# Dilated attention: one fused VectorE operation per head for mask, scaling and maximum

## The chip, the core and the metric

The kernel runs on one core of a Trainium2 chip. A core has five engines that each run their own instructions in order and wait for one another through semaphores: TensorE (PE) multiplies matrices into PSUM, VectorE (DVE) and ScalarE (ACT) work element by element, GpSimd (POOL) and SyncE (SP) here mostly start transfers. The metric is the device time of one execution, in microseconds (us). A trace of one profiled execution tells when each instruction ran.

## The reference, cut to what matters

The reference is one decoder layer: an input projection, dilated sliding-window attention, gated linear attention, a small cross attention and a mixture of experts. The change is in the dilated attention of the 4096-token prompt, which computes, for each of three groups (window, dilation) and each block of 128 queries with its own and the previous block of keys:

```python
s = jnp.einsum('brnqhd,brnkhd->brnhqk', qs, ks) * A_SCALE      # 8 heads, 128 queries x 256 keys
valid = (band[None] & has_key)[None, None, :, None]
s = jnp.where(valid, s, -jnp.inf)
m = jnp.max(s, axis=-1, keepdims=True)
p = jnp.exp(s - m)
l = jnp.sum(p, axis=-1, keepdims=True)
o = jnp.einsum('brnhqk,brnkhd->brnqhd', p / l, vs)             # and m + log(l), to combine the groups
```

## The kernel before

The layer is a sequence of stages, each a function with its own buffers. A stage ends in a barrier of all engines (Phase.clear, L136 to L138), so what one stage saves moves the whole rest forward.

`dilated` (L559) walks through 96 steps, 32 for each group; a step is one block of 128 queries with all 8 heads. The heads go in two halves of four, h = 0 and h = 1 (`HH` = 4). In 75 steps there are two blocks of keys, so a half has 4 x 256 = 1024 score columns; in 21 steps, the first block of each strided row (`first`, so w = 128), there is one block and a half has 512 columns. The order in group 3 is one step of the one kind, one of the other, 16 times over. Below, a pair means such a short step and the full step behind it.

What each engine does in step t:

- PE: transposes the queries of step t+1 (`turn_q`, L786), transposes the probabilities of half 0 of step t-1 (`turn_p`, L804), computes the scores of step t into `s_ps` (L772, event `scored`), transposes the keys of t+1 (`turn_k`, L792), then the probabilities of half 1 of t-1, and multiplies those of both halves with the values (`weigh_values`, L816). The multiplication of half h waits for `pT_ready[h]`.
- DVE: waits for `o_taken` of step t-2, then for each half: copies the transposed probabilities of step t-1 from PSUM (`take_pT`, L748), adds the mask `bias` to the four heads' scores in one operation (L738, event `masked`), takes the maximum of each head in one `tensor_reduce` into `mx` (L740), and multiplies that by -SCALE into `ms` (L742, event `max_ready`). A `drain` stands between the three.
- ACT: copies the queries of t+1 (`take_q`, L709), then for each half waits for `max_ready[h]` and runs four exponentials (L689), one for each head, exp(SCALE * sm + ms), whose sums it accumulates in `ms`; after half 0 it copies the keys of t+1 (`take_k`, L715); at the end `finish` of step t-1 (L703, L704, event `o_taken`) and the load of the values.

DVE and ACT thus hand each half over once, and DVE begins step t+1 only after ACT has finished step t's last half and the copies of `finish`.

Of the kernel before, what the change touches and what calls it, by code (L numbers as in the profile page):

```python
# [24 lines left out]
AX = mybir.AxisListType  # L25

P = 128
# [6 lines left out]
AH, AD = 8, 64  # L34
# [10 lines left out]
NEG = -1.0e30  # L45
# [84 lines left out]
def at(eng, t):  # L130

    return Turn(Pair(eng, t // 2), t % 2)
# [426 lines left out]
def dilated(nc, Z, U, prompt_caches, sample_caches):  # L559
# [5 lines left out]
    SCALE = AD ** -0.5  # L565
    HH = AH // 2
    with ExitStack() as ctx:
        ph = Phase(nc, ctx, "dl")
        ident = ph.sb("ident", [P, P])
        bias = ph.sb("bias", [P, 2, 2, P])  # L570
# [2 lines left out]
        qT = ph.sb("qT", [P, 2, 4, P])  # L573
        kT = ph.sb("kT", [P, 4, 2, P])
        sm = ph.sb("sm", [P, 2, HH, 2 * P])
        mx = ph.sb("mx", [P, 2, HH])
        pr = ph.sb("pr", [P, 2, HH, 2 * P])
        pT = ph.sb("pT", [P, 2, HH, 2, P])
        ms = ph.sb("ms", [P, 2, 2 * AH])
        u_sb = ph.sb("u", [P, 2, UW])  # L580
        t_ps = ph.ps("tps")
        s_ps = [ph.ps(f"sps{h}", 1024) for h in range(2)]
# [9 lines left out]
        max_ready = [ph.event(f"max_ready{h}") for h in range(2)]  # L592
        masked = [ph.event(f"masked{h}") for h in range(2)]
        exps_done = [ph.event(f"exps_done{h}") for h in range(2)]
        p_turned = [ph.event(f"p_turned{h}") for h in range(2)]
        pT_ready = [ph.event(f"pT_ready{h}") for h in range(2)]
        o_ready, o_taken = ph.event("o_ready"), ph.event("o_taken")
        block = ctx.enter_context(nc.Block())

        def blocks(eng, step):  # L600


            done = 0
            for g, (_, dil) in enumerate(GROUPS):
                pairs = SEQ // (dil * P) // 2

                def head(r, n, last=False):
                    pair = Pair(eng, n)
                    step(Turn(pair, 0), g, r, True, 0 if g == 0 else 2, False)
                    step(Turn(pair, 1), g, r + P * dil, False, 1, last)  # L610

                def rest(r, n):
                    with eng.Fori(1, pairs) as m:
                        pair = Pair(eng, m + n)
                        for k in range(2):
                            step(Turn(pair, k), g, m * (2 * P * dil) + (r + k * P * dil), False, 2, False)

                if dil == 1:
                    head(0, done)
                    rest(0, done)  # L620
                elif pairs > 1:
                    with eng.Fori(0, dil) as r:
                        head(r, r * pairs + done)
                        rest(r, r * pairs + done)
                else:
                    with eng.Fori(0, dil - 1) as r:
                        head(r, r + done)
                    head(dil - 1, dil - 1 + done, last=True)
                done += dil * pairs
            return done  # L630

        def rows(ap, row, dil):
            return ap[bass.ds(row, P, step=dil), :]
# [3 lines left out]
        @block.sync  # L637
        def _(sp):
            ph.grant(sp)
            for col, of_prompt, of_sample in zip((ZK, ZV), prompt_caches, sample_caches):  # L640
                sp.dma_start(of_prompt[0, 0].rearrange("r h d -> r (h d)"), Zr[SEQ - WBUF:SEQ, col:col + AW]
                             ).then_inc(cached, 16)
                sp.dma_start(of_sample[0][:, WBUF - DEC_T:WBUF].rearrange("b r h d -> b r (h d)"),
                             Zr[SEQ:TOKENS, col:col + AW].rearrange("(b r) w -> b r w", r=DEC_T)).then_inc(cached, 16)

            def step(t, g, row, first, before, last):
                dil = GROUPS[g][1]
                sp.wait_ge(k_turned, t.back2)
                sp.wait_ge(q_turned, t.back2)
                sp.dma_start(qkv[:, t.p, :], rows(Zr[:, 0:2 * AW], row, dil)).then_inc(qk_loaded[t.p], 16)  # L650

            blocks(sp, step)
            sp.wait_ge(cached, 64)
# [23 lines left out]
        @block.scalar  # L677
        def _(act):
            def step(t, g, row, first, before, last):
                p = t.p  # L680
                if not last:
                    take_q(t.next)
                w = P if first else 2 * P
                for h in range(2):
                    act.wait_ge(max_ready[h], t.now)
                    act.wait_ge(p_turned[h], t.back1)
                    for j in range(HH):
                        a = AH + 2 * j + h
                        ins = act.activation(pr[:, h, j, 0:w], sm[:, h, j, 0:w], ACT.Exp,  # L689
                                             bias=ms[:, p, a - AH:a - AH + 1], scale=SCALE,  # L690
                                             accum_out=ms[:, p, a:a + 1])
                    ins.then_inc(exps_done[h], 1)
                    if h == 0 and not last:
                        take_k(t.next)
                if before:
                    finish(t.prev)
                act.dma_start(v_sb[:, p, :], rows(Zr[:, ZV:ZV + AW], row, GROUPS[g][1])).then_inc(v_loaded[p], 16)

            def finish(t):
                act.drain()  # L700
                act.wait_ge(o_ready, t.now)
                act.wait_ge(u_free, t.back2)
                act.activation(u_sb[:, t.p, AW:UW], ms[:, t.p, :], ACT.Copy)  # L703
                act.activation(u_sb[:, t.p, 0:AW], o_ps[:, :], ACT.Copy).then_inc(o_taken, 1)  # L704

            def take_q(t):
                act.wait_ge(q_turned, t.now)
                act.wait_ge(scored[1], t.back2)
                act.activation(qT[:, t.p, :, :], t_ps[:, :].rearrange("p (j r) -> p j r", j=4), ACT.Copy  # L709
                               ).then_inc(qT_ready, 1)  # L710

            def take_k(t):
                act.wait_ge(k_turned, t.now)
                act.wait_ge(scored[1], t.back1)
                act.activation(kT[:, :, t.p, :], t_ps[:, :].rearrange("p (j r) -> p j r", j=4), ACT.Copy  # L715
                               ).then_inc(kT_ready, 1)

            take_q(at(act, 0))
            take_k(at(act, 0))
            n = blocks(act, step)  # L720
            finish(at(act, 2 * n - 1))

        @block.vector
        def _(dve):
            dve.wait_ge(consts, 1)

            def step(t, g, row, first, before, last):
                p = t.p
                w = P if first else 2 * P
                dve.wait_ge(o_taken, t.back2)  # L730
                for h in range(2):
                    if before:
                        take_pT(t.prev, h, before)
                    dve.wait_ge(scored[h], t.now)
                    dve.wait_ge(exps_done[h], t.back1)
                    s = s_ps[h][:, :].rearrange("p (j k) -> p j k", j=HH)[:, :, 0:w]
                    b = bias[:, p, :, :].rearrange("p s k -> p (s k)")[:, 0:w].unsqueeze(1).to_broadcast([P, HH, w])
                    dve.tensor_tensor(sm[:, h, :, 0:w], s, b, ALU.add).then_inc(masked[h], 1)  # L738
                    dve.drain()
                    dve.tensor_reduce(mx[:, h, :], sm[:, h, :, 0:w], AX.X, ALU.max)  # L740
                    dve.drain()
                    dve.tensor_scalar(ms[:, p, h:AH:2], mx[:, h, :], -SCALE, None, ALU.mult  # L742
                                      ).then_inc(max_ready[h], 1)

            def take_pT(t, h, n):
                dve.wait_ge(p_turned[h], t.now)
                dve.wait_ge(o_ready, t.back1)
                dve.tensor_copy(pT[:, h, :, 0:n, :],  # L748
                                pT_ps[:, :].rearrange("p (j s r) -> p j s r", j=HH, s=2)[:, :, 0:n, :]
                                ).then_inc(pT_ready[h], 1)  # L750

            n = blocks(dve, step)
            for h in range(2):
                take_pT(at(dve, 2 * n - 1), h, 2)
# [2137 lines left out]
```

## Time and profile before

| | us |
|---|---|
| median of 3 runs (11068.57 to 11076.56) | 11070.71 |
| the profiled execution | 11076.71 |
| its span, first to last instruction | 11074.7 |
| busy in the span: PE / DVE / ACT | 9550.2 / 7403.4 / 4539.3 |

The profiled execution lies 6.0 us above the median and 2.0 us above its own span. A row of the timeline gives the start (us from the span's start), the duration, the engine, the line, the operation, what it writes and reads with partitions x elements, how many instructions were merged (xN), and in brackets the idle time of the engine before it and what ended that. PEclk is the granted clock of TensorE as a share of full speed; it has two levels, 0.50 (1.2 GHz) and 1.00 (2.4 GHz), and a number between them is a mean.

### The profile page before, as it was taken

To read this page: it belongs to the slowest core of one execution; us is meant where nothing else is said; L and a number is where in the kernel's file an instruction comes from. 1 tells how busy PE (TensorE), PEld (TensorE's weight loads), DVE (VectorE), ACT (ScalarE), POOL (GpSimd) and SP (SyncE) were. 2 spreads that over 40 slices of the span, in tenths; PEclk is the share of its full clock that TensorE was granted. 3 is DMA by queue.
4 is the path that set the end of the run, shared out by engine and by line. 5 is a ranking of instruction groups with operands and counts; after the bars stand their busy time and mean duration, and the time that the engine had idled before them with its cause. 6 is when DMAs were issued, how large, how long until landed. Compare 5 with 4: busy or idle time off the path is not lost. (4 is left out here: it accounts for less than half of the span.)

```text
span 11074.7 us, 145683 instructions
## 1 busy us (share of the span) xinstructions
PE 9550.2 (86%) x42008; PEld 6914.6 (62%) x42009; DVE 7403.4 (67%) x10643; ACT 4539.3 (41%) x6779; POOL 646.1 (6%) x788
## 2 busy tenths in 40 slices
PE   7989979876669999849999999999999999999800
PEld 5768868765324555437777777777777777777500
DVE  4445456658425555448888888888888888888623
ACT  1223345551101111105565565656555565655400
POOL 0100000001000000000000000000000000000023
PEclk9999978888779999869999999999999999999955
DMA  7321133333431111113233323232332333232256
GB/s 279 113 81 73 66 114 96 103 101 111 147 113 64 65 61 67 46 36 116 89 123 131 114 97 116 95 132 80 131 118 112 113 129 116 95 132 80 97 187 209
DMA packets 322177, 1202.91 MB, mean 109 GB/s; under 512 B 54340, under 2 KB 64807, under 8 KB 282167
## 3 DMA queue, kind: packets, MB, share of 16 engines
q1 hardware_dynamic: 190262, 773.35, 19.9%
q10 hardware_dynamic: 81888, 249.01, 6.0%
q0 software_dynamic: 49952, 179.68, 5.0%
q8 instruction: 33, 0.54, 0.0%
q14 instruction: 42, 0.34, 0.0%
HBM read 2807.51 MB, written 305.42 MB: 281 GB/s over the span
## 5 line engine op out<-in xcount | busy, mean ns | idle before, releaser
L2614 DVE TENSOR_TENSOR ex_w_lo<-ex_w,ex_w_hi 128x1024 fp32r<-128x1024 f32 x1500 | 1770.4, 1222 | 115.1 <-ACT ex_w_hi L2547 55.9
L2547 ACT ACTIVATE ex_w_hi<-ex_w 128x1024 fp32r<-128x1024 f32 x1500 | 1506.2, 1052 | 284.3 <-PE ex_hps L2708 195.1
L2720 PE MATMUL ex_hps<-ex_w,ex_xT 128*128 128x512 f32 x3600 | 1571.3, 593 | 2.2 <-ACT ex_xT_hi L2561 1.6
L2621 DVE TENSOR_TENSOR ex_w_lo<-ex_w,ex_w_hi 128x1024 fp32r<-128x1024 f32 x1192 | 1445.8, 1223 | 125.1 <-ACT ex_w_hi L2555 14.9
L2555 ACT ACTIVATE ex_w_hi<-ex_w 128x1024 fp32r<-128x1024 f32 x1192 | 1266.2, 1062 | 343.1 <-PE ex_hps L2708 271.2
L2720 PEld LDWEIGHTS ex_hps<-ex_w,ex_xT 128*128 128x128 f32 x3600 | 683.5, 190 | 805.3 <-issue 791.9
L2708 PE MATMUL ex_hps<-ex_w_hi,ex_xT_hi 128*128 128x512 f32 x3000 | 939.7, 394 | 0.0
L2708 PE MATMUL ex_hps<-ex_w_hi,ex_xT_lo 128*128 128x512 f32 x3000 | 926.0, 390 | 0.0
L2708 PE MATMUL ex_hps<-ex_w_lo,ex_xT_hi 128*128 128x512 f32 x3000 | 925.2, 390 | 0.0
L2708 PE MATMUL ex_yps<-ex_w_hi,ex_aT_hi 128*128 128x512 f32 x2384 | 747.8, 395 | 0.0
L2708 PE MATMUL ex_yps<-ex_w_lo,ex_aT_hi 128*128 128x512 f32 x2384 | 734.5, 389 | 0.0
L2581 ACT ACTIVATE ex_hb<-ex_glu 128x1024 f32<-128x1024 f32 x150 | 175.2, 1168 | 1364.2 <-DVE ex_glu L2658 1364.2
L2708 PE MATMUL ex_yps<-ex_w_hi,ex_aT_lo 128*128 128x512 f32 x2384 | 733.9, 389 | 0.0
L543 PE MATMUL p_zps<-p_w_hi,p_xT_hi 128*128 128x512 f32 x1584 | 638.6, 403 | 31.1 <-DVE p_w_lo L508 17.7
L2708 PEld LDWEIGHTS ex_hps<-ex_w_lo,ex_xT_hi 128*128 128x128 f32 x3000 | 563.1, 188 | 119.9
L2708 PEld LDWEIGHTS ex_hps<-ex_w_hi,ex_xT_lo 128*128 128x128 f32 x3000 | 563.1, 188 | 118.6
L543 PE MATMUL p_zps<-p_w_lo,p_xT_hi 128*128 128x512 f32 x1584 | 626.2, 395 | 0.0
L543 PE MATMUL p_zps<-p_w_hi,p_xT_lo 128*128 128x512 f32 x1584 | 625.0, 395 | 0.0
L2708 PEld LDWEIGHTS ex_hps<-ex_w_hi,ex_xT_hi 128*128 128x128 f32 x3000 | 552.3, 188 | 107.5 <-issue 0.5
L2654 DVE TENSOR_TENSOR ex_y<-ex_yps,ex_b 128x1024 f32<-128x1024 f32 x149 | 182.5, 1225 | 619.2 <-PE ex_yps L2708 619.2
L689 ACT ACTIVATE dl_pr<-dl_sm,dl_ms 128x256 f32<-128x256 f32 (+1 forms) x768 | 363.0, 474 | 426.3 <-DVE dl_ms L742 426.3
L2708 PEld LDWEIGHTS ex_yps<-ex_w_lo,ex_aT_hi 128*128 128x128 f32 x2384 | 447.6, 188 | 94.1
(421 smaller groups left out, 14019.0 us busy)
## 6 DMA issues: line engine op xcount, KB each, us to landing
ex_w<-in_exp_w SPq DMA_DIRECT2D x1296, 1024.0 KB
ex_w<-in_exp_w SPq DMA_DIRECT2D x1288, 512.0 KB
ex_b<-in_exp_b SPq DMA_DIRECT2D x162, 1024.0 KB
slot_rows<-ex_y ACTq DMA_DIRECT2D x162, 512.0 KB, 2.7
ex_b<-in_exp_b SPq DMA_DIRECT2D x161, 512.0 KB
dl_qkv<-z_rows SPq DMA_DIRECT2D x96, 512.0 KB
p_x<-in_x_prompt SPq DMA_DIRECT2D x64, 512.0 KB
out<-in_cache_swa_k SPq DMA_DIRECT2D x8, 4080.0 KB
```

The costliest lines, as they stand in the source:

```text
L543: ins = pe.matmul(z_ps[c][:, :], x[:, p, k, :], w[:, k, c * CH:(c + 1) * CH], start=(k == 0 and i == 0), stop=(k == KD - 1 and i == 2))
L689: ins = act.activation(pr[:, h, j, 0:w], sm[:, h, j, 0:w], ACT.Exp, bias=ms[:, p, a - AH:a - AH + 1], scale=SCALE, accum_out=ms[:, p, a:a ...
L2547: act.activation(w_hi[:, u % RING, :], unit1(u), ACT.Copy).then_inc(u1_hi, 1)
L2555: act.activation(w_hi[:, (U1 + k) % RING, :], w2_sb[:, k, :], ACT.Copy).then_inc(u2_hi, 1)
L2581: act.activation(hb[:, 0:2 * FF:2], glu[:, :], ACT.Sigmoid, scale=ALPHA).then_inc(sig_ready, 1)
L2614: dve.tensor_tensor(w_lo[:, u % RING, :], unit1(u), w_hi[:, u % RING, :], ALU.subtract).then_inc(u1_lo, 1)
L2621: dve.tensor_tensor(w_lo[:, (U1 + k) % RING, :], w2_sb[:, k, :], w_hi[:, (U1 + k) % RING, :], ALU.subtract).then_inc(u2_lo, 1)
L2654: dve.tensor_tensor(y[:, :], y_ps[:, :], b2_sb[:, :], ALU.add).then_inc(y_taken, 1)
L2708: ins = pe.matmul(out[:, at_:at_ + 512], a[:, k, :], w[:, slot, c * 512:(c + 1) * 512], start=(n == 0 and i == 0), stop=(n == KD - 1 and i ...
L2720: ins = pe.matmul(h_ps[:, c * 512:(c + 1) * 512], xT[:, k, :], w1_sb[:, k, c * 512:(c + 1) * 512], start=(k == 0), stop=False, skip_group_ ...
```

## The change

For each head of a half, one `tensor_tensor_reduce` takes the place of the head's share in the three operations: it reads the scores from PSUM and the mask, writes (score + mask) * -SCALE to `sm`, and the minimum over the row, started from 1e30, to `ms`. This minimum is -SCALE times the maximum, what the third operation wrote before. The exponential reads `sm` with scale -1. `mx` goes. Two drains become one, after which `max_ready` is raised by an instruction of its own; another such instruction, on a new event `mask_begun` for which nobody waits, stands ahead of each half's four operations; `masked` is raised by the last of the four.

```diff
-        mx = ph.sb("mx", [P, 2, HH])
-        o_ready, o_taken = ph.event("o_ready"), ph.event("o_taken")
+        o_ready, o_taken, mask_begun = ph.event("o_ready"), ph.event("o_taken"), ph.event("mask_begun")
...
-                                             bias=ms[:, p, a - AH:a - AH + 1], scale=SCALE,
+                                             bias=ms[:, p, a - AH:a - AH + 1], scale=-1.0,
...
-                    s = s_ps[h][:, :].rearrange("p (j k) -> p j k", j=HH)[:, :, 0:w]
-                    b = bias[:, p, :, :].rearrange("p s k -> p (s k)")[:, 0:w].unsqueeze(1).to_broadcast([P, HH, w])
-                    dve.tensor_tensor(sm[:, h, :, 0:w], s, b, ALU.add).then_inc(masked[h], 1)
+                    dve.sem_inc(mask_begun, 1)
+                    s = s_ps[h][:, :].rearrange("p (j k) -> p j k", j=HH)
+                    b = bias[:, p, :, :].rearrange("p s k -> p (s k)")[:, 0:w]
+                    for j in range(HH):
+                        a = 2 * j + h
+                        ins = dve.tensor_tensor_reduce(sm[:, h, j, 0:w], s[:, j, 0:w], b, -SCALE, -NEG, ALU.add, ALU.min,
+                                                       ms[:, p, a:a + 1])
+                    ins.then_inc(masked[h], 1)
                     dve.drain()
-                    dve.tensor_reduce(mx[:, h, :], sm[:, h, :, 0:w], AX.X, ALU.max)
-                    dve.drain()
-                    dve.tensor_scalar(ms[:, p, h:AH:2], mx[:, h, :], -SCALE, None, ALU.mult
-                                      ).then_inc(max_ready[h], 1)
+                    dve.sem_inc(max_ready[h], 1)
```

## Rows read from the trace of the kernel before

**Rows 1.** Busy times in the dilated stage: span, PE, PEld, DVE, ACT, POOL, PEclk, DMA
```profile
1437.00:2452.00 1015.00, 900.33 (x6384) 806.62 (x6380) 651.19 (x768) 549.70 (x1917) 52.05 (x96) 0.83 0.32 99
```

**Rows 2.** Longest waits in that stage: engine, line, for whom: total us, times, longest
```profile
ACT dl_pr L689 <- DVE dl_ms L742: 426.3, 191, 6.4
DVE dl_pT L748 <- ACT dl_u L704: 245.8, 83, 3.2
```

**Rows 3.** Timeline, DVE, one full step and the neighbouring steps' starts
```profile
2027.20 1.23 DVE L748 COPY dl_pT<-dl_pTps 128x1024 f32<-128x1024 f32 x1 [2.98 <-ACT dl_u L704]
...
2038.28 1.22 DVE L748 COPY dl_pT<-dl_pTps 128x1024 f32<-128x1024 f32 x1 [3.16 <-ACT dl_u L704]
2039.42 1.21 DVE L738 TENSOR_TENSOR dl_sm<-dl_sps,dl_bias 128x1024 f32<-128x1024 f32 x1
...
2042.13 1.22 DVE L748 COPY dl_pT<-dl_pTps 128x1024 f32<-128x1024 f32 x1
2043.27 1.22 DVE L738 TENSOR_TENSOR dl_sm<-dl_sps,dl_bias 128x1024 f32<-128x1024 f32 x1
...
2049.03 1.23 DVE L748 COPY dl_pT<-dl_pTps 128x1024 f32<-128x1024 f32 x1 [2.98 <-ACT dl_u L704]
```

**Rows 4.** Timeline, ACT, the same step: first exponential of each half, end of finish
```profile
2042.23 0.51 ACT L689 ACTIVATE dl_pr<-dl_sm,dl_ms 128x256 f32<-128x256 f32 x1 [3.27 <-DVE dl_ms L742]
...
2046.08 0.51 ACT L689 ACTIVATE dl_pr<-dl_sm,dl_ms 128x256 f32<-128x256 f32 x1 [1.29 <-DVE dl_ms L742]
...
2048.42 0.58 ACT L704 ACTIVATE dl_u<-dl_ops 128x512 f32<-128x512 f32 x1
```

**Rows 5.** Timeline, PE, the same step: values of half 1, scores of the next step
```profile
2043.40 2.00 PE L816 MATMUL dl_ops<-dl_v,dl_pT 128*128 128x64 f32 x16 [0.96 <-DVE dl_pT L748]
...
2046.65 2.00 PE L772 MATMUL dl_sps<-dl_kT,dl_qT 64*128 64x256 f32 x16
```

**Rows 6.** Three full steps: span, PE busy, PEclk, DMA
```profile
2027.00:2060.00 33.00, 26.55 (x230) 1.00 0.31 96
```

**Rows 7.** A clock fall: timeline of PE, then half a microsecond with PE busy, PEclk
```profile
1506.75 3.28 PE L816 MATMUL dl_ops<-dl_v,dl_pT 128*128 128x64 f32 x16 [0.84 <-DVE dl_pT L748]
...
1507.50:1508.00 0.50, 0.50 (x4) 0.50 0.00 0
```

**Rows 8.** Timeline, DVE: where 54 full steps and 19 pairs begin and end
```profile
1456.20 1.23 DVE L748 COPY dl_pT<-dl_pTps 128x1024 f32<-128x1024 f32 x1 [3.14 <-ACT dl_u L704]
...
2421.59 1.23 DVE L748 COPY dl_pT<-dl_pTps 128x1024 f32<-128x1024 f32 x1 [3.00 <-ACT dl_u L704]
```

**Rows 9.** Timeline, DVE and PE, one pair: short step, scores, full step, next pair
```profile
2312.50 1.23 DVE L748 COPY dl_pT<-dl_pTps 128x1024 f32<-128x1024 f32 x1 [3.16 <-ACT dl_u L704]
...
2319.36 2.00 PE L772 MATMUL dl_sps<-dl_kT,dl_qT 64*128 64x256 f32 x16
...
2321.39 1.22 DVE L738 TENSOR_TENSOR dl_sm<-dl_sps,dl_bias 128x1024 f32<-128x1024 f32 x1
...
2330.64 1.22 DVE L748 COPY dl_pT<-dl_pTps 128x1024 f32<-128x1024 f32 x1 [3.16 <-ACT dl_u L704]
```

**Rows 10.** Timeline, DVE, next stage: operations of 256 columns, no drain between
```profile
2605.84 0.74 DVE L1056 TENSOR_TENSOR gl_att<-gl_attps,gl_tri 128x256 f32<-128x256 f32 x2
2606.51 0.41 DVE L1047 SCALAR_TENSOR_TENSOR gl_qk<-gl_zf,gl_eb 128x256 f32<-128x256 f32 x1
```

**Rows 11.** Timeline, DVE, sample attention: operation with accumulator, drain, next operation
```profile
3014.56 1.48 DVE L1427 SCALAR_TENSOR_TENSOR ds_pr<-ds_pr,ds_mult 64x1288 f32<-64x1288 f32 x1
3015.98 0.07 DVE L1427 DVE_READ_ACCUMULATOR ds_pr<-ds_pr,ds_mult 64x1 f32 x1
3016.14 0.15 DVE L1430 RECIPROCAL ds_stat<-ds_stat 64x1 f32<-64x1 f32 x1
```

**Rows 12.** Timeline, first stage: DVE, drain and event of its own, POOL waiting
```profile
300.05 1.28 DVE L463 TENSOR_TENSOR p_z<-p_zps,p_hr 128x512 f32<-128x512 f32 x2
...
301.45 2.41 POOL L343 TENSOR_TENSOR p_z<-p_z,p_qkg 128x1024 f32<-128x1024 f32 x1 [15.68 <-DVEq L466]
```

## The prediction

> **What bounds the kernel now.** I first read the busy times of the dilated stage as one stretch, because the stages are parted by barriers and only this stage changes. It takes 1015 us of the span, and no engine fills it: DVE is busy 651 us, ACT 550 us, PE 900 us at a mean granted clock of 0.83 [rows 1]. So something is handed round. The view of the waits names it: ACT's exponentials wait 426 us for `ms` from L742, and DVE's copy L748 waits 246 us for ACT's copy in `finish` [rows 2]. Each engine waits for the other, once per step and in turn.
>
> The timeline of one full step at full clock shows the ring [rows 3, 4]. DVE begins with L748 at 2038.28. The mask addition of half 0 starts 1.14 us later, and the next L748 2.71 us after that; between these two lie the addition, the maximum and the scaling. Half 1's addition follows after 1.14 us, and ACT's exponentials of half 1 start 2.81 us behind it. From there to DVE's next L748 it is 2.95 us: four exponentials and `finish`. The sum is 1.14 + 2.71 + 1.14 + 2.81 + 2.95 = 10.75 us, the whole step; this one and the one ahead of it take 10.92 us on average. Of that, 5.52 us (2.71 + 2.81) are the part that the change rewrites, and all of it is on the path.
>
> PE stands beside the ring with little room. In three such steps at full clock it is busy 26.55 of 33 us, 8.85 us a step [rows 6]. The scores of the next step end at 2048.65, and DVE wants them 1.14 us after its copy of 2049.03, so PE has 1.5 us in hand there [rows 3, 5]. One idle time of PE comes back in every step: half 1's values wait 0.84 to 0.96 us for `pT_ready` [rows 5, 7]. Behind such a wait the granted clock falls to 0.50, the 1.2 GHz level, and the 16 products take 3.28 us where they take 2.00 at 2.4 GHz [rows 5, 7]. Then the scores come late and the step is longer. How much that costs: from 1456.20 to 2421.59 lie 54 full steps and 19 pairs [rows 8]; a pair takes 18.14 us [rows 9], so a full step takes (965.39 - 19 x 18.14) / 54 = 11.49 us, 0.57 more than at full clock.
>
> **The change part by part.** *The fused operations.* Two operations of 256 columns, one source in PSUM and one in SBUF as here, start 0.335 us apart where no drain parts them [rows 10]. The row of an operation with an accumulator shows a second instruction behind it that reads the accumulator; it lasts 0.07 us, and the next operation starts 0.16 us after it, with a drain between [rows 11]. I take 0.08 for it, near its duration, since no drain stands between the four heads. Four starts are thus 0.415 us apart. Bounds: 0.335 if there is no such second instruction, 0.495 if it costs the full 0.16.
>
> From the first fused operation to the next L748: 3 x 0.415 + 0.335 for the fourth + 0.16 for its accumulator and the drain [rows 11] + 0.05 for the event = 1.79 us, in place of 2.71. From the first to ACT's exponential: 3 x 0.415 + 0.335 + 0.07 + 0.12 = 1.77 us, in place of 2.81. The 0.12 is the hand-over by drain and an event of its own: DVE's two operations end at 300.05 + 1.28 = 301.33, and POOL starts at 301.45 [rows 12]. Saved: 0.92 + 1.04 us a step.
>
> Here a rule speaks against the change. In the rows, an operation of 256 columns costs 0.335 us between starts and 0.41 alone [rows 10]. The Trainium skill, page VectorE: DVE Perf Modes, section on the TRN2 errata, charges each operation from PSUM a fixed 120 cycles at 0.96 GHz beside its columns, so 0.39 us at 256, and advises 512 elements or more. By that estimate each of the eight operations would cost 0.06 us more and the step would save 1.4 us, not 1.9; the trace disagrees as long as operations overlap, and I go by the row.
>
> *The event `mask_begun`.* Nobody waits for it. It stands behind L748, which still runs, so it may cost nothing; at most it costs the 0.12 of the hand-over row [rows 12]. I take 0.05 a half, nearer to the covered end, 0.10 a step. Net saving: 0.92 + 1.04 - 0.10 = 1.86 us a full step.
>
> *What costs nothing.* The exponential has the same shape with another constant. `masked` comes from the fourth fused operation; for it waits PE's scoring of the next step, which starts at 2046.65, while the fused operations of half 1 would end near 2043.27 - 0.87 + 1.7 = 2044.1 [rows 3, 5]. No transfer and no queue of SP or POOL is passed.
>
> *What is late next.* The short steps save nothing: from L748 at 2312.50, PE has its transposes, the values of both halves, and scores that end at 2319.36 + 2.00 = 2321.36; the addition starts 0.03 us later [rows 9]. That path is PE's alone and 8.9 us long. The full step behind it (9.25 us to the next pair, ended by ACT's `finish`) saves the 1.86. In the other full steps the ring comes to 10.92 - 1.86 = 9.06 us against PE's 8.85 at full clock: PE is all but full. Two things then pull against each other. `pT_ready[1]` comes 0.92 - 0.05 = 0.87 us earlier, so the idle 0.84 to 0.96 us, behind which the clock falls, all but closes; yet where the clock does fall, PE has only half a microsecond less than it had to catch up. I let these cancel and keep the 0.57 us: 11.49 becomes 9.63.
>
> *The sum.* 54 full steps and the 21 behind a short one, 75 x 1.86 = 139.5 us. The profiled execution took 11076.7 us, so 10937 is expected against it; it lies 6.0 us above the median of the runs, and on the median's scale the forecast is 11070.7 - 139.5 = 10931 us.
>
> **The rivals.** *PE takes the ring's place.* If PE at mixed clock ends last in every one of the 54 steps, only what lies ahead of `pT_ready[1]` counts, 0.92 - 0.05 = 0.87 us: 54 x 0.87 + 21 x 1.86 = 86 us, 10985. For it speaks PE's 8.85 of 9.06 us; against it, that its idle time is what went ahead of the falls. An accumulator read of 0.16 us leads to nearly the same time: 8 x 0.08 x 75 = 48 us less, 10979.
>
> *The clock stays up.* With the idle time closed the 0.57 us may go too: 54 x 0.57 = 31 us more, 10900. Without a second instruction for the accumulator it would be 48 us more, 10883.
>
> *Slower: the fused operation takes two cycles a column.* No row shows this operation. A second pass of 256 columns is 0.27 us more (the 0.335 is one pass and its start), eight times 0.27 = 2.16 us, so a step loses 0.30 us and the kernel 22 us: 11093. With the accumulator read at 0.16 it loses 0.94 us a step, 70 us in all: 11141. It decides from 1.86 / 8 = 0.23 us more per operation on, that is, where starts are over 0.65 us apart. Against it: the accumulating operation of the rows takes 1.48 us for 1288 columns, one pass, with both sources in SBUF [rows 11]. The Trainium skill, page Vector Engine (DVE) Microarchitecture Reference, section Points that are easy to get wrong, says that such an operation with two SBUF sources that aren't bf16 runs at half its rate; the trace disagrees (1.15 ns a column, both sources fp32), and here only one source lies in SBUF.
>
> **How the numbers follow.** Forecast with its spread (10931): 0.47. Clock up or no accumulator read (10883 to 10900): 0.17. PE in the ring's place or a dear accumulator read (about 10980): 0.20. Two cycles a column: 0.10, half of it within 0.2% (11093) and half beyond. Some cost per operation of near 0.23 us, the point above: 0.06, around no change. The range goes from the one rival to past the other, 10885 to 11000. A measurement of this kernel can tell about 0.2%, 22 us, from no change. Faster: 0.47 + 0.17 + 0.20 = 0.84. The 0.16 left halves: 0.05 of the two-cycle case and 0.03 of the last on either side of slower by 0.2%, so 0.08 within and 0.08 slower.
>
> **What would show it.** The timeline of DVE after: four operations 0.33 to 0.50 us apart, L748 about 1.8 us behind the first, ACT's exponential about as far. The busy times of the stage: a span near 875 us. The waits: half 1's values waiting for L748 far less than 0.8 us a step. Granted clock: above 0.83 if the idle time mattered, lower if I am wrong on it. The forecast fails if starts are over 0.65 us apart, or if DVE's additions wait for the scores in most full steps.

## The result, and the profile after

| | before | after |
|---|---|---|
| median of 4 runs each, us | 11069.64 (11061.25 to 11076.56) | 10876.47 (10876.12 to 10880.37) |
| the profiled execution / its span, us | 11076.71 / 11074.7 | 10880.37 / 10878.8 |

The ratio is 0.9827 [0.9810, 0.9844] (in brackets here and below its 95% interval): 193 us faster. The forecast was 139.5 us, and 10876 lies below the low end of the range, 10885. The next stage's first POOL instruction, a memset of `gl_ident`, starts at 2460.78 before and at 2260.99 after, so up to the end of the dilated stage 199.8 us are won. (The profiled executions lie above their medians, by 7.1 us before and 3.9 us after, and so 196.3 us apart.)

Busy times of the stage after, the line that answers to [rows 1] (span, PE, PEld, DVE, ACT, POOL, PEclk, DMA, GB/s):

```profile
1437.00:2255.00 818.00, 762.62 (x6386) 684.79 (x6384) 456.97 (x1728) 547.26 (x1917) 52.12 (x96) 0.97 0.40 122
```

DVE lost 194 us of work, nearly as much as the stage. But PE, whose instructions didn't change, is busy 138 us less, and the granted clock rose from 0.83 to 0.97. That is the first sign that more moved than DVE's lengths. The longest waits after, in the form of [rows 2]; lines moved by one, so L749 is the copy `take_pT`, L688 the exponential, L743 the instruction that raises `max_ready`, L817 the values:

```profile
DVE dl_pT L749 <- ACT dl_u L703: 267.4, 88, 3.4
ACT dl_pr L688 <- DVEq L743: 228.7, 171, 4.5
...
PE dl_ops L817 <- DVE dl_pT L749: 16.4, 21, 0.8
```

The same wait of PE, from the waits of the kernel before:

```profile
PE dl_ops L816 <- DVE dl_pT L748: 67.3, 75, 2.0
```

ACT's exponentials wait half as long as before. The ring is still there (DVE waits for `finish`), and PE's wait ahead of the values is down from 67 to 16 us. One full step after, timeline of DVE, to be laid beside [rows 3]:

```profile
1802.90 1.23 DVE L749 COPY dl_pT<-dl_pTps 128x1024 f32<-128x1024 f32 x1 [3.03 <-ACT dl_u L703]
1804.04 0.41 DVE L740 CUSTOM_DVE_ANT_0 dl_sm<-dl_sps,dl_bias 128x256 f32<-128x256 f32 x1
1804.38 0.08 DVE L740 DVE_READ_ACCUMULATOR2_ANT dl_ms<- 128x1 f32 x1
1804.38 0.42 DVE L740 CUSTOM_DVE_ANT_0 dl_sm<-dl_sps,dl_bias 128x256 f32<-128x256 f32 x1
...
1805.41 0.08 DVE L740 DVE_READ_ACCUMULATOR2_ANT dl_ms<- 128x1 f32 x1
1805.71 1.22 DVE L749 COPY dl_pT<-dl_pTps 128x1024 f32<-128x1024 f32 x1 [0.21 <-issue]
1806.85 0.41 DVE L740 CUSTOM_DVE_ANT_0 dl_sm<-dl_sps,dl_bias 128x256 f32<-128x256 f32 x1
...
1811.52 1.22 DVE L749 COPY dl_pT<-dl_pTps 128x1024 f32<-128x1024 f32 x1 [3.21 <-ACT dl_u L703]
```

ACT's exponentials of the two halves in that step, in the form of [rows 4]:

```profile
1805.58 0.51 ACT L688 ACTIVATE dl_pr<-dl_sm,dl_ms 128x256 f32<-128x256 f32 x1 [2.03 <-DVEq L743]
...
1808.39 0.51 ACT L688 ACTIVATE dl_pr<-dl_sm,dl_ms 128x256 f32<-128x256 f32 x1 [0.25 <-DVEq L743]
```

And PE's values of both halves, in the form of [rows 5]:

```profile
1805.17 3.82 PE L817 MATMUL dl_ops<-dl_v,dl_pT 128*128 128x64 f32 x32
```

The reading: the fused operations start 0.34 us apart, and the accumulator's read starts in the same hundredth as the next operation. From the first fused operation to the next copy it is 1.67 us (1804.04 to 1805.71), to ACT's exponential 1.54 us (1804.04 to 1805.58, and again 1806.85 to 1808.39). The step is 1811.52 - 1802.90 = 8.62 us; it alternates with 8.44, so 8.53 on average. PE runs the 32 products of both halves as one block: nothing waits between them any more.

### The profile page after: what moved, and what is told of

It is laid out like the page before. It is cut to its first block and busy times, and to the rows that moved or that the text cites. A ratio compares the mean times of both kernels' runs of the same rounds, so it can differ in the third digit from the quotient of the medians.

```text
span 10878.8 us, 146452 instructions
## 1 busy us (share of the span) xinstructions
PE 9417.8 (87%) x42008; PEld 6794.3 (62%) x42009; DVE 7204.9 (66%) x11603; ACT 4537.1 (42%) x6779; POOL 646.2 (6%) x788
## 5 line engine op out<-in xcount | busy, mean ns | idle before, releaser
L2709 PEld LDWEIGHTS ex_yps<-ex_w_hi,ex_aT_lo 128*128 128x128 f32 x2384 | 447.5, 188 | 93.6
```

Source lines behind the costliest of these rows:

```text
L2709: ins = pe.matmul(out[:, at_:at_ + 512], a[:, k, :], w[:, slot, c * 512:(c + 1) * 512], start=(n == 0 and i == 0), stop=(n == KD - 1 and i ...
```

## The experiments

**The theory**: a part of what the forecast misses is lengths on the ring, the larger part is the clock, which falls behind PE's wait ahead of half 1's values. **The rivals**: it is the amount of PE's idle time, wherever it lies; or only the ring's length counts.

Each kernel is set beside runs of the kernel before on the same chip, whose medians were 11068.2 to 11069.6. The table gives for each what the trace shows of the stage, in us: the mean full step of the first group (its steps 3 to 30, by the starts of DVE's half 0 copy); the mean granted clock from 1460 to 1740 us, which lies in that group or, in the kernels of 10952 us and less, runs up to 41 us past it (in the kernel after, group 1 by itself is at 1.00); the time of the 62 steps that begin with the same copy as the first row of [rows 8], 54 full steps and 4 pairs (groups 1 and 2); and that of the 16 pairs of group 3.

| kernel | median | full step | clock | 62 steps | 16 pairs |
|---|---|---|---|---|---|
| before | 11069 | 11.50 | 0.80 | 690.6 | 290.2 |
| after | 10876 | 8.53 | 0.99 | 528.1 | 256.5 |
| half 0 fused alone | 11001 | 9.79 | 1.00 | 612.2 | 291.7 |
| half 1 fused alone | 11042 | 11.12 | 0.83 | 673.8 | 278.6 |
| after, addition ahead of the copy | 11035 | 11.05 | 0.82 | 669.5 | 274.0 |
| after, addition behind the copy | 10952 | 9.43 | 1.00 | 587.3 | 275.5 |
| before, with filler | 11086 | 10.83 | 1.00 | 666.3 | 320.7 |
| half 1 alone, with filler | 10989 | 9.57 | 1.00 | 593.5 | 297.4 |
| before, late wait | 11025 | 9.77 | 0.99 | 645.6 | 288.4 |
| before, half 1's copy early | 11146 | 11.95 | 0.86 | 727.3 | 322.9 |
| after without the minimum | 10871 | 8.44 | 1.00 | 522.7 | 256.3 |
| after, late wait | 10872 | 8.41 | 0.99 | 524.4 | 256.8 |
| after, no drain | 10870 | 8.28 | 0.99 | 513.7 | 255.9 |
| after, late wait and no drain | 10857 | 8.23 | 1.00 | 510.9 | 256.6 |

What lies behind the stage, from the next stage's first memset to the end, took between 8608.7 and 8621.4 us in these traces (8613.9 before, 8617.8 after). No edit touches it, so differences of a few us between medians are read from the stage. The trace of before is of an execution 7 us above the median.

### One half alone

In the first kernel half 0 is fused and half 1 stays as before, in the second the other way round (the cut tells it in words):

```diff
-                    (as before, both halves)
+                    if h == 0:      # second kernel: h == 1
+                        (the four fused operations)
+                    else:
+                        (addition, maximum, scaling)
```

> Half 0 by the fused operations, half 1 as before. The change shortened the stretch of half 0 by 1.04 us (2.71 to 1.67) and that of half 1 by 1.27 us (2.81 to 1.54). Theory (clock): PE's wait for half 1's copy, behind which its clock falls, closes already here, so a full step goes from 11.49 to 10.92 - 1.04 = 9.88 us: 54 x 1.61 + 21 x 1.04 = 109 us less than before, about 10961 us, granted clock in the stage above 0.95. Rival (lengths alone): 75 x 1.04 = 78 us less, about 10992, clock near 0.85.

> Half 1 by the fused operations, half 0 as before. Theory (clock): PE's wait for half 1's copy stays at 0.84 us and the clock goes on falling behind it; what half 1 saves is lost in part in steps where PE at 1.2 GHz ends last: 50 to 80 us less than before, 10990 to 11020 us, clock 0.80 to 0.85, so a smaller gain than with half 0 alone though the stretch is shortened by more. Rival (lengths alone): 75 x 1.27 = 95 us less, about 10975, a larger gain than with half 0 alone.

Half 0 alone: 11001.25, ratio 0.9941 [0.9924, 0.9958], 68 us. Half 1 alone: 11041.59, 0.9975 [0.9964, 0.9986], 28 us. Together they give 96 us; both fused at once give 193. Each is slower than every time expected of it. But half 0 alone, which shortens the ring by less, won more, as the theory says and lengths alone don't. With half 0 fused the clock in the stretch is 1.00, and the full steps of group 1 are 9.70 and 9.88 us without exception; with half 1 alone the clock is 0.83. What PE does there with half 1 alone, timeline:

```profile
1565.50 1.90 PE L828 MATMUL dl_ops<-dl_v,dl_pT 128*128 128x64 f32 x16
1568.35 2.90 PE L828 MATMUL dl_ops<-dl_v,dl_pT 128*128 128x64 f32 x16 [0.95 <-DVE dl_pT L760]
1571.05 1.06 PE L798 MATMUL dl_tps<-dl_ident,dl_qkv 128*128 128x128 f32 x4
...
1573.75 3.12 PE L784 MATMUL dl_sps<-dl_kT,dl_qT 64*128 64x256 f32 x16
```

The wait of 0.95 us ahead of half 1's values is that of [rows 5, 7], and behind it the transposes and the scores run at the lower level: 3.12 us for scores that take 2.00. So fusing half 1, which lies behind this wait, shortens the ring but leaves the cause of the falls; fusing half 0 takes it away. In the full steps that is what the theory says. On the time, half 0 alone fell short of it: group 3 won nothing. There a pair mostly takes 7.87 + 9.30 us, but some take 11.0 + 11.1. PE's timeline in one of these:

```profile
2208.36 1.16 PE L784 MATMUL dl_sps<-dl_kT,dl_qT 64*128 64x128 f32 x16
2211.77 0.66 PE L804 MATMUL dl_tps<-dl_ident,dl_qkv 128*128 128x128 f32 x4 [2.24 <-ACT dl_qT L709]
...
2213.23 6.91 PE L828 MATMUL dl_ops<-dl_v,dl_pT 128*128 128x64 f32 x32
```

This fall has another wait ahead of it, between the scores and the key transposes. In group 1 it is 1.0 to 1.3 us long and the clock stays up; behind the short step's halved scores it is 2.24 us, and the 32 products that follow take 6.91 us, against 3.68 in the pair before. In this trace six falls, all in short steps, lie behind such a wait of 2.1 to 2.3 us. So the wait ahead of half 1's values isn't the only one behind which the clock falls.

### The same added work on either side of the copy

To the kernel after, an addition of 800 columns on a buffer of its own is added per step: once ahead of half 1's copy, once behind it. The ring grows alike; only the copy comes later in the one and not in the other.

```diff
+                    if h == 1:
+                        dve.tensor_tensor(pad[:, 1, :], pad[:, 0, :], pad[:, 0, :], ALU.add)
                     if before:
                         take_pT(t.prev, h, before)
...
                         take_pT(t.prev, h, before)
+                    if h == 1:
+                        dve.tensor_tensor(pad[:, 1, :], pad[:, 0, :], pad[:, 0, :], ALU.add)
```

> The changed kernel with an idle addition of 800 columns (about 0.90 us) on DVE in each step ahead of half 1's copy, so that PE waits for that copy again. The ring is 0.90 us longer: 75 x 0.90 = 68 us, about 10944 us, if the length is all that counts. Theory (clock): the wait of about 0.85 us brings the clock falls back, up to 0.57 us a full step or 31 us more: 10955 to 10975 us, clock 0.80 to 0.90.

> The same addition behind half 1's copy, ahead of half 1's fused operations: the ring is as long as with the addition ahead of the copy, but PE does not wait for the copy. Theory (clock, by the place of the wait): about 10944 us and a clock above 0.95, less than with the addition ahead of the copy. Rival (clock, by how much PE idles in a step, wherever): the same time and clock as with the addition ahead of the copy, 10955 to 10975 us.

Ahead of the copy: 11035.45, ratio 0.9969 [0.9957, 0.9982], 159 us above after and 60 above the upper end expected by the theory. Behind it: 10951.60, 0.9896 [0.9880, 0.9913], 75 us above after, near the 68 us of 75 x 0.90. Waits of PE in the stretch, with the addition ahead of the copy:

```profile
PE dl_ops L821 <- DVE dl_pT L753: 20.8, 26, 0.8
```

and behind it:

```profile
PE dl_tps L797 <- ACT dl_qT L710: 23.7, 30, 1.7
```

PE idles no less in the second (25 of 280 us, against 20; 0.8 us a step in both), but ahead of the key transposes, right behind the scores. The clock in the stretch is 0.82 in the first and 1.00 in the second, and the full step is 11.05 us against 9.43, which is 8.53 + 0.90. So in these full steps it is not the amount of idle time; its place decides.

The falls cost 11.05 - 9.43 = 1.62 us a step here, where at most 0.57 was expected. With the addition ahead of the copy, DVE's next half 0 copy waits not for `finish` but for PE, which runs at mixed clock:

```profile
1608.87 1.23 DVE L753 COPY dl_pT<-dl_pTps 128x1024 f32<-128x1024 f32 x1 [4.43 <-PE dl_pTps L809]
```

### PE's wait filled with products

If the wait ahead of half 1's values is the cause, then work in its place must end the falls, even work that is thrown away. Four of half 0's eight products are issued a second time, in the kernel before and in the one with half 1 alone fused:

```diff
+                    if h == 0:
+                        for j in range(2):
+                            hd = 2 * j
+                            for s in range(n):
+                                pe.matmul(o_ps[:, hd * AD:(hd + 1) * AD], pT[:, 0, j, s, :],
+                                          v_sb[:, s, hd * AD:(hd + 1) * AD], start=(s == 0), stop=(s == n - 1))
```

> The kernel before, with four of half 0's eight value products issued a second time (same operands, same result) right behind them, so that PE has about 0.95 us of work where it waited 0.84 to 0.96 us for half 1's copy. If that idle time ahead of half 1's values is what lets the clock fall: the falls go, full steps come to the 10.9 us of full clock, 54 x 0.57 = 31 us faster, 11039 us, and the mean granted clock of the stage is 0.95 or more instead of 0.83. If the falls come from elsewhere, or PE is too full to bear the extra products: no gain, 11070 us, or up to 54 x 0.95 = 51 us slower, with the clock as before.

> Half 1 alone fused, with the same repeated products behind half 0's values. Half 1 alone gave 11042 us where the ring's lengths promise 75 x 1.27 = 95 us. If the idle time ahead of half 1's values took the rest back through the clock: the falls go, the full step is set by the larger of the ring, 10.92 - 1.27 = 9.65 us, and PE, 8.85 + 0.95 = 9.8 us; 54 x (11.49 - 9.8) + 21 x 1.27 = 118 us faster than before, 10950 us, at a mean clock of 0.95 or more. If the rest was lost to something else: 11042 us again, or slower by the extra products.

In the kernel before: 11086.14 against 11069.40, ratio 1.0013 [1.0004, 1.0022]. It is 17 us slower where 31 us faster was expected: the time is a miss. Busy times of the stretch before:

```profile
1460.00:1740.00 280.00, 259.03 (x1749) 234.12 (x1749) 182.98 (x197) 145.00 (x489) 12.97 (x24) 0.80 0.30 92
```

and with the products:

```profile
1460.00:1740.00 280.00, 249.09 (x2079) 221.97 (x2077) 192.30 (x208) 153.10 (x518) 13.61 (x26) 1.00 0.32 98
```

PE has more work in every step, runs more instructions in the stretch, and is busy less. The full step is 10.83 us instead of 11.50, and groups 1 and 2 take 24 us less. The pairs took that back: 320.7 - 290.2 = 30 us more for the 16 of group 3, 1.9 us each. Two copies of DVE there, 20.5 us apart, in place of the 18.14 of [rows 9]:

```profile
2305.80 1.22 DVE L748 COPY dl_pT<-dl_pTps 128x1024 f32<-128x1024 f32 x1 [3.15 <-ACT dl_u L704]
...
2326.30 1.23 DVE L748 COPY dl_pT<-dl_pTps 128x1024 f32<-128x1024 f32 x1 [3.15 <-ACT dl_u L704]
```

In a pair the path is PE's own [rows 9], so extra products lie on it, about 1 us for a full step's and half of that for a short one's; the rest of the 1.9 I leave open.

With half 1 alone fused the filler wins: 10989.33, ratio 0.9927 [0.9913, 0.9940], 52 us faster with more work than without it. The clock goes from 0.83 to 1.00 and the full step from 11.12 to 9.57 us, below the 9.8 that was expected. The time fell 39 us short, and again in the pairs: 297.4 us, 18.6 a pair, where 18.14 - 1.27 = 16.87 was counted on, 28 us of the 39. There the clock still falls in every pair, to a mean of 0.87 in group 3: a short step has half as many repeated products, and behind them PE still waits 1.18 us for half 1's copy.

### A shorter ring with the wait left where it is, and the wait moved

Two edits of the kernel before. In the first, DVE waits for `o_taken` only behind half 0's copy:

```diff
-                dve.wait_ge(o_taken, t.back2)
                 for h in range(2):
                     if before:
                         take_pT(t.prev, h, before)
+                    if h == 0:
+                        dve.wait_ge(o_taken, t.back2)
```

> The kernel before, with DVE's wait for the copies of finish moved behind half 0's probability copy, so that this copy (1.14 us of the ring) runs beside ACT. What lies between the two probability copies, 2.71 + 1.14 us, is untouched. If a shorter ring alone pays: 75 x 1.14 = 85 us faster, 10985 us. If the wait ahead of half 1's values decides: it stays at 0.8 us or more, the clock keeps falling, PE becomes the bound and the gain is no larger than that of half 1 alone, 0 to 30 us, 11040 to 11070 us, at a mean clock of 0.83 to 0.85.

11024.95, ratio 0.9956 [0.9942, 0.9969]: 44 us, between the two expectations. The trace shows both in one execution. From 1456 to 1755 us the full steps are 9.71 and 9.86 us at a clock of 0.99, 1.06 us under the 10.83; from 1755 to 2080 they are mostly 11.3 to 11.7 us at 0.82. PE's timeline in the first and in the second stretch:

```profile
1572.83 2.00 PE L773 MATMUL dl_sps<-dl_kT,dl_qT 64*128 64x256 f32 x16
1576.11 0.65 PE L793 MATMUL dl_tps<-dl_ident,dl_qkv 128*128 128x128 f32 x4 [1.27 <-ACT dl_qT L709]
...
1577.47 3.92 PE L817 MATMUL dl_ops<-dl_v,dl_pT 128*128 128x64 f32 x32
...
1860.54 1.90 PE L817 MATMUL dl_ops<-dl_v,dl_pT 128*128 128x64 f32 x16
1863.27 2.48 PE L817 MATMUL dl_ops<-dl_v,dl_pT 128*128 128x64 f32 x16 [0.83 <-DVE dl_pT L749]
1865.54 1.06 PE L787 MATMUL dl_tps<-dl_ident,dl_qkv 128*128 128x128 f32 x4
```

The same instructions run in two ways. Where PE waits 1.27 us behind the scores, the values run as one block and the clock stays up; once PE is late and waits 0.83 us ahead of half 1's values, it falls and keeps PE late. The expectation that this wait would stay in every step was wrong: with the earlier copy it went, until the first short step.

In the second edit half 1's copy moves behind half 0's addition:

```diff
-                    if before:
-                        take_pT(t.prev, h, before)
+                    if before and h == 0:
+                        take_pT(t.prev, 0, before)
...
                     dve.tensor_tensor(sm[:, h, :, 0:w], s, b, ALU.add).then_inc(masked[h], 1)
+                    if before and h == 0:
+                        take_pT(t.prev, 1, before)
```

> The kernel before, with half 1's copy moved in DVE's order from behind half 0's scaling to behind half 0's mask addition: the same work and the same length of the ring, but PE need not wait for that copy. ACT gets half 0's maximum 1.2 us later and so the keys' copy, so PE will wait about as long elsewhere, ahead of the transposes of the queries. Theory (clock, by the place of the wait): full steps go from 11.49 to 10.9 us, 54 x 0.57 = 31 us less than before, about 11040 us, clock above 0.93. Rival (clock, by any wait of this size): no change, 11070, clock about 0.83. Rival (the order costs): slower than before.

11145.67, ratio 1.0068 [1.0052, 1.0085]: 77 us slower. PE's longest wait in the stretch:

```profile
PE dl_tps L788 <- ACT dl_kT L715: 47.7, 24, 2.0
```

The values no longer wait, but the copy delays half 0's maximum, with it ACT's exponentials and its copy of the keys, and PE now waits 2.0 us a step for that, ahead of the query transposes; the clock is 0.86. Here the theory's 11040 fell: to move the wait is not to remove it. At this place too the clock falls behind the wait, here one of 2.0 us.

### The price of the accumulator

The fused operation without its minimum; a constant shift of -60 takes the place of the maximum, which is left out:

```diff
                         ins = dve.tensor_tensor_reduce(sm[:, h, j, 0:w], s[:, j, 0:w], b, -SCALE, -NEG, ALU.add, ALU.min,
-                                                       ms[:, p, a:a + 1])
+                                                       None)
```

> The changed kernel without the minimum: the fused operation writes only its 256 columns, and a constant shift of -60 takes the place of the maximum, so no instruction reads the accumulator. Price of the accumulator read alone: 0.08 us by the prediction, then the starts would be 0.335 - 0.08 = under 0.3 us apart (they are 0.345 now) and the kernel 75 x 8 x 0.08 = 48 us faster, about 10828. If the read is hidden beside the next operation, starts stay about 0.335 apart and only its last end counts: 75 x 2 x 0.08 = 12 us at most, 10864 to 10876.

10871.01, ratio 0.9820 [0.9803, 0.9836], 5 us under after. Four operations, merged into one row, end 1.41 us after the first starts:

```profile
1607.78 1.41 DVE L741 CUSTOM_DVE_ANT_0 dl_sm<-dl_sps,dl_bias 128x256 f32<-128x256 f32 x4
```

With 0.42 for the last, three starts take 0.99 us, 0.33 each, against 0.343 with the read ((1805.07 - 1804.04) / 3, where 1805.07 is the start of the fourth). The read costs about 0.01 us, and the time is one that was expected if it is hidden; 8 x 0.08 x 75 = 48 us would have come out at the price of the forecast.

### What limits the kernel after

Two small edits of the kernel after, alone and together: the `o_taken` wait behind half 0's copy, as above; and no drain and no instruction of its own ahead of `max_ready`:

```diff
-                    ins.then_inc(masked[h], 1)
-                    dve.drain()
-                    dve.sem_inc(max_ready[h], 1)
+                    ins.then_inc(max_ready[h], 1)
...
-                pe.wait_ge(masked[0], t.back1)
-                pe.wait_ge(masked[1], t.back1)
+                pe.wait_ge(max_ready[0], t.back1)
+                pe.wait_ge(max_ready[1], t.back1)
```

> The changed kernel with DVE's wait for the finish of two steps back (o_taken) moved behind half 0's copy, which does not touch what finish reads: 1.14 us leave the ring. Theory: PE, busy about 8.1 of 8.53 us in a full step, takes the ring's place at about 8.1 us; 54 x 0.4 + 21 x 1.0 = 43 us less than the changed kernel, about 10835 us, clock 0.95 or more. Rival: PE's order (the transposes of half 0 wait for half 1's copy of the step before) holds the step where it is: 10876 us.

> The changed kernel without the drain and the event of its own behind the four fused operations: the fourth raises max_ready itself, for which PE waits too in place of masked. From the last accumulator read to ACT's exponential it is 0.17 us now, to the next copy 0.30 us. If the drain and the event are worth 0.1 us each time, 75 x 0.2 to 0.3 = 15 to 22 us less than the changed kernel, 10854 to 10861 us. If the hand-over takes as long anyway, 10876.

> The kernel after with both small edits: the wait for finish behind half 0's copy, and no drain and no instruction of its own for the hand-over. Each alone gave 5 to 6 us where lengths promised 15 to 40. If PE's own work of 8.3 us a step is now the bound: 10862 to 10871 us, the second edit adds next to nothing. If the two shortened different ends of the ring and add: 10865 us or less, near 10865; if the ring still bound: 10840 us or less.

The late wait gives 10871.63, ratio 0.9820 [0.9804, 0.9837]; no drain gives 10870.31, 0.9821 [0.9804, 0.9837]; both give 10856.98, 0.9809 [0.9795, 0.9822], the fastest kernel here, its runs (10856.13 to 10863.20) all below those of after. That is a time expected if the two add (10865 or less), not if PE already binds behind one of them (10862 to 10871). In the stage they nearly add: by the sums of the table's last two columns, after 784.6 us, the late wait 3.4 less, no drain 15.0 less, both 17.1 less. The 5, 6 and 19 us of the medians differ from that by what the other stages did; no drain's took 8621 us, the longest of all.

So in the stage no drain gave what was expected of it (15 to 22 us), and the late wait, from which 40 us were expected, almost nothing. Waits of the kernel with both, over the stage:

```profile
DVE dl_pT L747 <- PE dl_pTps L803: 246.1, 117, 3.6
...
DVE dl_sm L740 <- PE dl_sps L771: 128.7, 82, 45.6
```

With the copy freed from `finish`, DVE waits for PE, in 117 and 82 cases: by these waits PE's own chain, 8.23 us a step, is now the bound, 0.30 below the step of after.

## Why the prediction was wrong, and where it was right

**Right: the ring and its parts.** The ring was the bound, and each part could be measured by itself at full clock. Against full steps of 10.83 us (the filler), half 0 alone gives 9.79 (9.70 and 9.88), so 1.04 saved; half 1 alone with the filler gives 9.57, so 1.26; both give 8.53, so 2.30, their sum. The lengths add once the clock is out of the way. The forecast was 0.87 and 0.99 of these, 1.86 in all.

**Wrong by size: the accumulator's read and the two events.** The step "I take 0.08 for it" is the term that was mis-sized: it measured 0.01. The row that it was taken from [rows 11] has a drain behind the read. What the drain and the event of its own cost shows in the kernel with no drain, where DVE's next copy starts together with the last read:

```profile
1605.33 0.08 DVE L739 DVE_READ_ACCUMULATOR2_ANT dl_ms<- 128x1 f32 x1
1605.33 1.22 DVE L746 COPY dl_pT<-dl_pTps 128x1024 f32<-128x1024 f32 x1
```

In the kernel after the copy starts 0.30 us behind that read (1805.41 to 1805.71); the drain and the event weren't tried apart. The bounds, 0.335 to 0.495 between starts, held; the measured 0.343 lies at the lower end. The event `mask_begun`, taken at 0.05, costs nothing that the timeline shows: the first fused operation starts 1.14 us behind the copy, as the addition did [rows 3]. A kernel without this event was not tried. First operation to exponential was 1.54 instead of 1.77 us, to the copy 1.67 instead of 1.79. In all 2.30 - 1.86 = 0.44 us a full step, 24 us in 54: six starts at 0.07 us less and the two events give 0.53, and 0.10 went back where the copy starts 0.64 us behind the fourth operation instead of 0.545.

**Wrong: "I let these cancel and keep the 0.57 us".** This is the larger miss. The clock's loss went wholly: at full clock the step before is 10.83 us, so the loss was 11.49 - 10.83 = 0.66 us a step, 36 us in 54 full steps, and after it the clock in the stretch is 0.99 where it was 0.80. The forecast had seen the cause, half 1's values waiting 0.84 to 0.96 us [rows 5, 7], and had worked out that this wait closes by 0.87. What it set against that, PE's lesser slack in steps where the clock falls, needs the fall first; with the cause gone there is none. The filler shows the cause by itself: more work for PE, no other change, and the falls in these steps end. Nor was 0.57 us what falls would have cost, had they stayed: on a shorter ring they cost more, 11.12 - 9.57 = 1.55 us a step with half 1 alone and 1.62 with the addition ahead of the copy.

**Right: the pair.** A short step saves nothing, since PE's chain binds it, and the full step behind it saves. A pair after, DVE's copy, the first fused operation of the full step, the next pair:

```profile
2094.68 1.22 DVE L749 COPY dl_pT<-dl_pTps 128x1024 f32<-128x1024 f32 x1 [3.37 <-ACT dl_u L703]
...
2103.66 0.42 DVE L740 CUSTOM_DVE_ANT_0 dl_sm<-dl_sps,dl_bias 128x256 f32<-128x256 f32 x1 [1.15 <-PE dl_sps L773]
...
2110.78 1.23 DVE L749 COPY dl_pT<-dl_pTps 128x1024 f32<-128x1024 f32 x1 [3.38 <-PE dl_pTps L805]
```

From the copy to the first fused operation 8.98 us, before 8.89 [rows 9]; from there to the next pair 7.12, before 9.25. The pair saves 2.04 us where 1.86 was forecast.

**The sum, with what was measured**: 54 x (2.30 + 0.66) = 160 us for the full steps, 36 of it by the clock, and 20 x 2.04 = 41 for the pairs, 201 in all. The table has 162.5 + 33.7 = 196 us for these steps; of the 5 between, 3 lie in three full steps behind a pair, which take 9.4 to 9.5 us after. With its first and last steps the stage gives 199.8, and other stages took 3.9 back (8613.9 and 8617.8): the spans lie 195.9 apart.

**Wrong: the low end of the range.** Both rivals on the fast side came true in effect (the second instruction is there, but costs next to nothing), and the range had counted each alone; its low end, 10885, even lay above the 10883 of one of them. Together, with 31 us for the clock and 48 for the accumulator, they give 10852, so 10876 would have lain inside. They don't exclude one another: one is a price on DVE, the other PE's clock.

**The other rivals.** PE didn't take the ring's place: in the step shown DVE's copy waits for `finish`, not for PE, though PE's 32 products and the rest leave it nearly no gap. The 8.85 us that the forecast set against the ring was too much: the 33 us of [rows 6] hold 230 of PE's instructions, where three full steps have 3 x 72 = 216, and after the change all 72 fit into 8.53 us. Two cycles a column: the operations start 0.343 us apart, far from the 0.65 from which that decides. The groups by line and shape, DVE after (count, busy time, mean ns of one):

```profile
L740 DVE CUSTOM_DVE_ANT_0 dl_sm<-dl_sps,dl_bias 128x256 f32<-128x256 f32 x600 | 217.4, 419 | 28.3 <-PE dl_sps L773 28.3
...
L740 DVE DVE_READ_ACCUMULATOR2_ANT dl_ms<- 128x1 f32 x768 | 63.7, 83 | 0.0
L740 DVE CUSTOM_DVE_ANT_0 dl_sm<-dl_sps,dl_bias 128x128 f32<-128x128 f32 x168 | 38.6, 285 | 48.7 <-PE dl_sps L773 48.0 <-issue 0.3
```

128 columns more cost 419 - 285 = 134 ns, so one operation has 285 - 134 = 151 ns beside its columns; between starts only 343 - 2 x 134 = 75 ns of it are left. The Trainium skill (VectorE: DVE Perf Modes, TRN2 errata) has a fixed 120 cycles for an operation from PSUM, an estimated 125 ns at its 0.96 GHz: nearer to the 151 ns of the one operation than to the 75 ns that it costs in a row of them. The forecast went by the row, and that was right.

## What to carry to other kernels

A wait of PE had two prices here: its length, and what the clock did behind it. When a change closes just the wait behind which a trace shows the clock falling, count that loss as a gain in the sum, as one of two outcomes with a time of its own, and don't cancel it against a fear. Such a cause can be tested by filling the wait with work that is thrown away: here the steps got shorter with more work, and the clock rose with it. And where two favourable mechanisms are independent, the range must reach to both at once.

## What the runs showed of the hardware

In the full steps of these kernels the place of PE's wait decides on the clock, not its length alone. In the stretch 1460 to 1740 us, waits of 0.7 to 0.97 us between the values of half 0 and of half 1 (before, half 1 alone, addition ahead of the copy) go with a mean clock of 0.80 to 0.83; waits of 0.6 to 1.3 us, and one of 1.7, between the scores and the key transposes (half 0 alone, addition behind the copy, filler) go with 1.00. At that second place the clock does fall in short steps, behind waits of 2.1 to 2.3 us that follow halved scores (half 0 alone). Waits of 2.0 us ahead of the query transposes go with 0.86. Why the places differ the runs don't show.

A fused operation's accumulator is read by an instruction of its own, 83 ns long on average in 768 cases, that starts with the next operation and costs it 0.01 us, where no drain stands behind it. With a drain and an event of its own behind it, the next copy starts 0.30 us after the read does; without them, together with it.
